# A ring of 20 places instead of 18 for streamed expert weights, five experts unrolled

### What is the reference?

```python
def moe(h, w_router, b_router, w_up, b_up, w_down, b_down):
    t = h.reshape(B * L, D)
    logits = (t @ w_router + b_router).astype(jnp.float32)
    top_val, top_idx = lax.top_k(logits, TOP_K)
    top_w = jax.nn.softmax(top_val, axis=-1)
    gates = jnp.einsum('nk,nke->ne', top_w, jax.nn.one_hot(top_idx, N_EXPERTS, dtype=jnp.float32))
    out = jnp.zeros((B * L, D), jnp.float32)
    for e in range(N_EXPERTS):
        u = t @ w_up[e] + b_up[e]
        glu = jnp.minimum(u[:, 0::2], SWIGLU_LIMIT)
        lin = jnp.clip(u[:, 1::2], -SWIGLU_LIMIT, SWIGLU_LIMIT)
        a = glu * jax.nn.sigmoid(SWIGLU_ALPHA * glu) * (lin + 1.0)
        out = out + gates[:, e:e + 1] * (a @ w_down[e] + b_down[e])
    return out
```

### What was edited?

The ring gets 20 places, and chunk c of the expert at position e lies in place (12e + c) mod 20. Sixty chunks are three turns, so five experts are unrolled. Each place has a home: a region of the large tile, a slot of the mixer's ring, or the room in the constants. For the two more places the context's tokens get a tile of their own (they shared two regions with the latent tokens, interleaved), one more region is allotted, the down projection's bias leaves the context's space for a small tile, in four groups of 32 partitions, and the scratch of the software DMA is halved. The order in which the first 20 chunks are loaded is new.

```diff
-PLACE = [0, 1, 6, 8, 9, 10, 7, 2, 3, 4, 5, 11, 12, 13, 14]
+PLACE = [6, 8, 9, 10, 0, 1, 7, 2, 3, 4, 5, 11, 12, 13, 14, 15]
-RING, GROUP, CHUNKS = 18, 6, 12
+RING, CHUNKS, TURN = 20, 12, 5
+HOME = [15, "room", 12, 13, 14, 11, 1, "ring4", "ring5", "ring6", "ring7", 4,
+        "ring0", "ring1", "ring2", "ring3", 2, 3, 7, 5]
 def place(e, c):
-    return GROUP * ((2 * e + 1 + c // GROUP) % 3) + c % GROUP
+    return (CHUNKS * e + c) % RING
...
-        xT = region(0, 2).rearrange("p (k t) -> p k t", k=KT)
-        xres, xctx = xT[:, :, 0:T], xT[:, :, T:2 * T]
+        xT = region(0, 2).rearrange("p (r k t) -> p r k t", r=2, k=KT)
+        xres, xctx = xT[:, 0], xT[:, 1]
...
-        bdn = xctx[0:32, 0:4, :]
+        bdn = adar
...
-            for q in range(4):
-                sp.dma_start(xT[:, 2 * q:2 * q + 2, :],
-                             xt[2 * q:2 * q + 2].rearrange("k p t -> p k t")).then_inc(sem(f"x_loaded{q}"), 16)
+            for q in range(2):
+                for r in range(2):
+                    sp.dma_start(xT[:, r, 4 * q:4 * q + 4, :],
+                                 xt[:, r, 4 * q:4 * q + 4]).then_inc(sem(f"x_loaded{q}"), 16)
...
+            chunk(0, 0, place(0, 0))
             sp.wait_ge(sem("z_mm"), KT)
-            chunk(0, 11, place(0, 11))
+            chunk(0, 1, place(0, 1))
+            sp.wait_ge(sem("act_ready"), 1)
+            for c in range(2, 6):
+                chunk(0, c, place(0, c))
+            sp.wait_ge(sem("unit_done"), 4 * 15)
+            chunk(0, 6, place(0, 6))
             for c in range(7, 11):
                 sp.wait_ge(sem("unit_done"), 4 * 15 + c - 6)
                 chunk(0, c, place(0, c))
-            sp.wait_ge(sem("act_ready"), 1)
-            for c in range(3):
-                chunk(0, c, place(0, c))
-            chunk(1, 5, place(1, 5))
-            for c in range(3, 7):
-                if c == 6:
-                    sp.wait_ge(sem("bup_split"), 5)
-                    chunk(1, 3, place(1, 3))
-                sp.wait_ge(sem("unit_done"), 4 * 16 + c - 2)
-                chunk(0, c, place(0, c))
+            sp.wait_ge(sem("bup_split"), 5)
+            chunk(0, 11, place(0, 11))
+            for c in range(4):
+                sp.wait_ge(sem("unit_done"), 4 * 16 + c + 1)
+                chunk(1, c, place(1, c))
+            sp.wait_ge(sem("evac_hyo"), 4)
+            chunk(1, 6, place(1, 6))
             sp.wait_ge(sem("tok_turned"), 4)
-            for c in (1, 2):
+            for c in (4, 5):
                 chunk(1, c, place(1, c))
             sp.wait_ge(sem("route_mm"), routed("turned_gate"))
             sp.wait_ge(sem("list_ready"), 4)
-            for c in (4, 0):
-                chunk(1, c, place(1, c))
+            chunk(1, 7, place(1, 7))
...
+            def behind(e, s, q, part):
+                for c in part:
+                    back = (c + CHUNKS - RING) // CHUNKS
+                    freed = (c + CHUNKS - RING) % CHUNKS
+                    if c in (part[0], 8):
+                        at = q + (back - 1)
+                        last = sp.value_load(lasts[0:1, at:at + 1] if isinstance(q, int) else
+                                             lasts[0:1, bass.ds(at, 1)], min_val=0, max_val=MAXI - 2)
                     if freed < KT:
                         sp.wait_ge(sem("up_used"), KT * last + (freed + 1))
                     else:
                         sp.wait_ge(sem("down_used"), 4 * last + (freed - KT + 1))
-                    chunk(e, c, place(place_e, c))
+                    chunk(e, c, place(s, c))
-            group(1, 1, 0, 1)
-            with sp.Fori(0, E - 4, 3) as m:
-                for s in range(2, 5):
-                    e = expert_at(m + s)
-                    group(e, 0, m + (s - 2), s)
-                    group(e, 1, m + (s - 1), s)
+            behind(1, 1, 1, range(8, CHUNKS))
+            with sp.Fori(0, E - 1 - TURN, TURN) as m:
+                for s in range(2, 2 + TURN):
+                    behind(expert_at(m + s), s, m + s, range(CHUNKS))
...
             for t in range(TT):
-                last = pe.transpose(bank[2][0:32, t * P:t * P + P], gate_[:, t, :], ident)
+                for g in range(0, P, 32):
+                    last = mm(bank[2][g:g + 32, t * P:t * P + P], gate_[:, t, :], ident, start=True, stop=True)
...
-            for part in ((0, 6), (6, E // 3)):
+            for part in ((0, 3), (3, E // TURN)):
                 with pe.Fori(*part) as m:
-                    for s in range(3):
+                    for s in range(TURN):
                         expert(m, s)
...
-                    pe.wait_ge(sem("bdn_loaded"), 16)
+                    pe.wait_ge(sem("bdn_loaded"), 64)
...
-            po.dma_start(bdn, bdown.rearrange("e (k n) -> e k n", n=256)).then_inc(sem("bdn_loaded"), 16)
+            for g in range(4):
+                po.dma_start(bdn[32 * g:32 * g + 32, :],
+                             bdown[:, g * 256:g * 256 + 256]).then_inc(sem("bdn_loaded"), 16)
...
-    nc = bacc.Bacc("TRN2", target_bir_lowering=False, num_devices=1, dynamic_dma_scratch_size=8192)
+    nc = bacc.Bacc("TRN2", target_bir_lowering=False, num_devices=1, dynamic_dma_scratch_size=4096)
```

More of the change, by code:

```diff
@@ L65 @@
 PARTS = [(0, 0), (1, 0), (0, 1), (1, 1)]
-PLACE = [0, 1, 6, 8, 9, 10, 7, 2, 3, 4, 5, 11, 12, 13, 14]
+PLACE = [6, 8, 9, 10, 0, 1, 7, 2, 3, 4, 5, 11, 12, 13, 14, 15]
 REGIONS = len(PLACE)
 ROUTE = ["count", "place", "seat", "turned_pos", "start", "list", "turned_gate", "itempos", "itemgate"]
-RING, GROUP, CHUNKS = 18, 6, 12
+RING, CHUNKS, TURN = 20, 12, 5
+HOME = [15, "room", 12, 13, 14, 11, 1, "ring4", "ring5", "ring6", "ring7", 4,
+        "ring0", "ring1", "ring2", "ring3", 2, 3, 7, 5]
 def place(e, c):
-    return GROUP * ((2 * e + 1 + c // GROUP) % 3) + c % GROUP
+    return (CHUNKS * e + c) % RING
 def turn_of(e, c):
-    return (2 * e + 1 + c // GROUP + 2) // 3
+    return (CHUNKS * e + c) // RING + 1
 def columns(parts):
@@ L122, in build_program @@
         con = mem[:, (REGIONS + 8) * 2048:]
-        chunks = mem[:, (REGIONS + 9 - RING) * 2048:(REGIONS + 9) * 2048]
         vec = sb("vec", [P, NVEC])
@@ L146, in region, with tile, place_loaded @@
             return regions[:, at:at + n, :].rearrange("p r n -> p (r n)")
[L148 to L154, removed]
+        def tile(where):
+            home = HOME[where]
+            if home == "room":
+                at = REGIONS + 8
+            elif isinstance(home, str):
+                at = REGIONS + int(home[4])
+            else:
+                at = PLACE.index(home)
+            return mem[:, at * 2048:at * 2048 + 2048]
+        def place_loaded(where):
+            home = HOME[where]
+            if isinstance(home, str) and home != "room":
+                return sem(f"ring_loaded{home[4]}"), 8 + (int(home[4]) < 4)
+            return sem(f"chunk_loaded{where}"), 0
         def routed(step):
@@ L251, in build_program @@
         brt = kcx[0:1, 1, 0:32]
-        gateT = kcx[0:32, 1, 0:T]
+        gateT = kcx[:, 1, 0:T]
         posT = kcx[0:64, 1, 256:256 + T]
@@ L272, in build_program @@
         parts = R3[:, 1792:2048]
-        bdn = xctx[0:32, 0:4, :]
-        zero = region(7)[0:32, 0:256].bitcast(BF16)
+        bdn = adar
+        zero = region(9)[0:32, 0:256].bitcast(BF16)
         def squared(base, k):
@@ L331, in chunk @@
                     "a p n -> (a p) n")
-                sp.dma_start(chunks[:, where * 2048:where * 2048 + 2048],
+                sp.dma_start(tile(where),
                              src).then_inc(place_loaded(where)[0], 16)
+            chunk(0, 0, place(0, 0))
             sp.wait_ge(sem("z_mm"), KT)
-            chunk(0, 11, place(0, 11))
+            chunk(0, 1, place(0, 1))
[4 more added lines that the diff above has]
+            chunk(0, 6, place(0, 6))
             for c in range(7, 11):
@@ L805, in _ @@
             for t in range(TT):
-                last = mm(half(2, 1)[:, t * MAXI:t * MAXI + MAXI], gateT[:, t * P:t * P + P], TQ[0:E, :],
+                last = mm(half(2, 1)[:, t * MAXI:t * MAXI + MAXI], gateT[0:E, t * P:t * P + P], TQ[0:E, :],
                           start=True, stop=True)
@@ L819, in weights @@
                 loaded_sem, before = place_loaded(place(s, c))
-                pe.wait_ge(loaded_sem, 32 * m + 16 * (before + turn_of(s, c)))
-                return chunks[:, place(s, c) * 2048:place(s, c) * 2048 + 2048]
+                pe.wait_ge(loaded_sem, 48 * m + 16 * (before + turn_of(s, c)))
+                return tile(place(s, c))
             def up(i, first, m, s):
@@ L844, in up @@
                 last.then_inc(sem("turned"), 1)
-            edge = [pe.alloc_register(f"edge{n}") for n in range(5)]
+            edge = [pe.alloc_register(f"edge{n}") for n in range(TURN + 2)]
             def load_edge(m, n):
-                pe.reg_mov(edge[n], pe.value_load(bounds[0:1, bass.ds(3 * m + n, 1)], min_val=min(n, 1),
```

(28 more changed lines are left out.)

### What does the profiler show before the change?

One profiled execution on the slowest core, in us unless ns is written; L12 is line 12 of the kernel. 1 busy time (PEld: TensorE's weight loads), 2 busy tenths in 40 slices (PEclk: granted clock), 3 DMA queues, 4 the chain that ended last, 5 costly groups with the idle time before them and its releaser, 6 DMA issues.

```text
span 1484.0 us, 29853 instructions
## 1 busy us (share of the span) xinstructions
PE 1319.1 (89%) x11432; PEld 694.0 (47%) x11433; DVE 366.4 (25%) x986; ACT 264.5 (18%) x462; POOL 24.6 (2%) x17
## 2 busy tenths in 40 slices
PE   7999999999999999999999887877988869777766
PEld 3788777788888633343433332322323313221212
DVE  5400234821302322222222221211221212111113
ACT  3000932111200221212111111111111111110011
POOL 1000000000030000000000000000000000000000
PEclk9999999999999899999999988988889989897877
DMA  9721345535256587969999999999999999999996
GB/s 353 310 89 57 131 181 199 202 110 198 102 194 244 231 346 286 411 255 424 420 422 420 421 422 422 422 422 422 422 421 421 422 422 422 422 422 422 421 421 250
DMA packets 68791, 482.50 MB, mean 325 GB/s; under 512 B 7660, under 2 KB 9037, under 8 KB 10734
## 3 DMA queue, kind: packets, MB, share of 16 engines
q1 hardware_dynamic: 68236, 480.32, 79.8%
q10 hardware_dynamic: 386, 1.32, 0.3%
q0 software_dynamic: 128, 0.26, 0.1%
HBM read 480.82 MB, written 1.05 MB: 325 GB/s over the span
## 4 chain that ended last, share of the span: by engine, by line
PE 59%; DMA 17%; SPq 11%; DVE 6%; issue 3%; ACT 3%; DVEq 0%; ACTq 0%
DMA mem<-in_wexp 16%; PE bank L829 16%; PE bank L418 15%; SPq L332 10%; PE bank L864 9%; PE bank L428 5%; PE bank L781 3%; PE bank L843 1%; PE bank L761 1%; PE bank L669 1%; DVE mem L1575 1%; DVE mem L1579 1%; DVE mem L1570 1%; PE bank L873 1%; PE bank L436 1%
## 5 line engine op out<-in xcount | busy, mean ns | idle before, releaser
L829 PE MATMUL bank<-mem 128*32 128x512 f32 x3264 | 431.5, 664 | 99.4 <-DMA mem<-in_wexp 97.2
L829 PEld LDWEIGHTS bank<-mem 128*32 128x32 f32 x3264 | 97.4, 115 | 396.4 <-DMA mem<-in_wexp 218.9
L418 PE MATMUL bank<-mem 128*128 128x256 f32 x1280 | 280.7, 380 | 1.7 <-DVE mem L1238 1.7
L418 PEld LDWEIGHTS bank<-mem 128*128 128x128 f32 x1280 | 242.1, 190 | 38.2 <-issue 6.1
L864 PE MATMUL bank<-mem 128*32 128x256 f32 x3264 | 203.1, 384 | 12.4 <-DMA mem<-in_wexp 12.0
L1569 DVE TENSOR_SCALAR mem<-bank 128x256 f32<-128x256 f32 x51 | 21.7, 425 | 489.2 <-PE bank L829 489.2
L864 PEld LDWEIGHTS bank<-mem 128*32 128x32 f32 x3264 | 90.6, 109 | 103.0 <-issue 42.5
L1119 ACT ACTIVATE mem<-mem 128x256 f32<-128x256 f32 x51 | 21.3, 417 | 441.2 <-DVE mem L1569 441.2
L1119 ACT ACT_TABLE_LOAD x51 | 65.4, 1283 | 44.4 <-issue 44.0
L781 PE MATMUL bank<-mem 32*128 32x256 f32 x832 | 59.6, 399 | 12.7 <-ACT mem L1126 10.1
L428 PE MATMUL bank<-mem 128*128 128x256 f32 x320 | 69.7, 379 | 0.0
(11 more groups left out here) (280 smaller groups left out, 823.3 us busy)
## 6 DMA issues: line engine op xcount, KB each, us to landing
mem<-in_wexp SPq DMA_DIRECT2D x384, 1024.0 KB, 25.8
mem<-in_wmix SPq DMA_DIRECT2D x68, 1024.0 KB, 6.0
mem<-in_xt SPq DMA_DIRECT2D x4, 512.0 KB, 7.2
mem<-in_window SPq DMA_DIRECT2D x1, 1024.0 KB, 12.4
out_t<-mem SPq DMA_DIRECT2D x8, 128.0 KB, 1.8
mem<-in_cons SPq DMA_DIRECT2D x1, 882.0 KB, 5.0
mem<-in_bup ACTq DMA_DIRECT2D x3, 256.0 KB, 7.3
mem<-in_hw SPq DMA_DIRECT2D x1, 512.0 KB, 10.6
```

The costliest lines, as they stand in the source:

```text
L418: last = mm(half(j, m), w[:, k, m * P:m * P + P], rhs[:, k, :], start=(k == 0), stop=(k == KT - 1))
L829: last = mm(bank[0][32 * q:32 * q + 32, :], xe[:, k % 2, k // 2, :], w[:, q * 512:q * 512 + 512], start=False, stop=(k == KT - 1))
```

### How fast was the old version?

| what | us |
| --- | --- |
| median of 3 runs | 1487.73 |
| lowest, highest | 1486.52, 1487.76 |
| the profiled execution's own time | 1485.87 |
| its span in the trace | 1484.0 |

### What happened to the run time?

Run time went up by 1.2%.

The change made the kernel slower: 1506.28 us median of 4 runs (1505.06 to 1507.38) against 1487.35 us before. The ratio is 1.0125, with a 95% interval of 1.0113 to 1.0138. The profiled execution took 1505.06 us, with a span of 1503.2 us: 19.2 us more than the 1484.0 us of before.

What follows compares the result with a forecast made beforehand. The prediction took the transfer of 384 MiB of expert weights to bound the kernel. It summed 1487.7 - 5.0 (two more places) + 0.3 (small costs) = 1483.0 us, between 1480.0 and 1486.8.

Steps and rivals of the forecast that it cites:

- fewer turns of the loop: In the experts' loop: fewer turns are off the path, so the sum has no term for them.
- the strongest way to lose: Larger unrolled program: engines wait 1.5 us for instructions at about six turns, adding 9 us, for 1492 us; slower: 0.09.
- no such stop at turns of three: At the loop's turns before the change: the rows show no 1.5 us wait for instructions.
- the stream of 384 MiB: Expert weights' transfer bounds the kernel, full at 422 GB/s from 680 us to its end, 2.485 us a chunk.
- the last wait for a place: Before 680 us: whichever wait was last, each later landing comes 5.0 us earlier and the span's end follows.
- The gain of two places: In the ring: chunks issue two further ahead, filling 7 us of holes with two transfers, 5.0 us saved.
- the larger wait for the context and the latent tokens: At the start: first squares wait for 1 MiB instead of 0.5 MiB, at most 1 us, probably hidden.
- The eight products for the gate: Before the first expert: they replace two transposes (0.54 us), costing at most about 0.5 us more.

### Why was the prediction wrong?

The forecast was 4.4 us faster; the kernel became 18.9 us slower. The main cause is code, not data. TensorE's turn of the experts' loop, three experts before and five after, grew from 1119 to 1865 instructions, and each of the four jumps back to its head then waited for instructions: gaps of 7.6, 5.4, 5.5 and 6.2 us at 684, 848, 1140 and 1277 us, and two shorter ones behind the first two, 3.0 and 2.5 us. Inside each of these gaps the trace has a transfer of code. With the same 20 places and the loop written out straight the kernel took 1488.8 us instead of 1506.3 us, and with the unrolling alone changed from three to six in the old ring it took 1502.6 us instead of 1487.2 us.

**The step that failed.** The prediction held that fewer turns of the loop were off the path, so its sum had no term for code. It named code only as the strongest way to lose, with a chance of 0.09 for any slowdown: six stops of 1.5 us, 9 us, for 1492 us, and set against it that "the rows show no such stop at turns of three". That no stop was seen at three says nothing of five. In the kernel before the body stayed in place and was not fetched again: its instruction queue moved 33 blocks of 16 KiB, the changed one 76, and both programs run the same work. The size of one stop was off too: the first jump back cost 14.2 us, and 1.5 us was a guess from no row.

The Trainium skill, in "Runtime: NRT & Kernel Launch", section "Instruction fetch mechanics", says that code comes in blocks of 16 KiB or 256 instructions, that TensorE's instruction memory holds 2048 instructions, and that a taken branch to a target outside the current window of two blocks waits for a fetch. The block size agrees with the trace (1.25 MB in 76 packets), and so does the stall at the jump back from a turn of 1865 instructions. Two figures do not agree, and there the measurement decides: by the 2048 a turn of 1865 would still fit, and by the window of two blocks a turn of 1119 would have stalled too, where the kernel before spent 0.5 us on such waits in all. The same section's remark that kernels prefer full unrolling where possible agrees only in part: the straight loops had no stop, but in the ring of 18 the straight code took 4.3 us more than the loop.

**Why one stop weighs so much.** The prediction was right that the stream of 384 MiB sets the end, that it is full from 680 us on, and that the last wait for a place before it decides. It did not draw the other half of that: at this point TensorE still sets when places come free, and there is almost no slack. The first turn of five ends at 684 us, just there. The sixth expert's chunks came free about 17 us later than before, 14.2 us by the jump back and 2.8 us by a later start, and the stream, 2.0 chunks ahead at 662 us, was 4.0 chunks behind at 720 us and 4.8 at 760 us. Those 4.8 chunks, 11.9 us, are the 17 us less the 5.0 us that two more places are worth. What is lost there is never regained, as every later chunk queues behind it. The later three jumps back opened no such hole: the DMA share stayed at 1.01 to 1.02 in the windows around them, as the stream was already what TensorE waited for.

**What the 19.2 us of span consist of**, by the chunks of 1 MiB still to come and 2.485 us a chunk: 4.0 chunks at 720 us are 9.9 us, already less the 5.0 us that the two places gave; 0.8 chunks more by 760 us are 2.0 us, as the sixth expert's last chunks came free late too (the DMA share was 0.71 in 740:745); 1.2 chunks more by 1400 us are 3.0 us at 420 to 421 GB/s instead of 422; and 4.3 us are an uneven end. Had all the DMA engines finished together, the 12.7 chunks left at 1450 us would have been in at 1481.6 us, but the last byte landed at 1486.8 us; before, this difference was 0.9 us. The last two terms were not in the prediction at all. That they come with the code is seen only as a pattern over seven profiles: kernels that fetched 67 to 76 blocks of code ended 4.1 to 5.2 us uneven, those that fetched 28 to 33 ended 0.9 to 1.4 us uneven. That a block holds back the one DMA engine that carries it is a guess that no run tested.

**The gain of two places was real.** The prediction took 5.0 us, two chunks of 2.485 us, from the two more places. Every kernel with 20 places had 320.0 chunks to come at 662 us, where those with 18 had 322.0. With the code written out straight in both, the ring of 20 took 1488.83 us and the ring of 18 1491.65 us, 2.8 us apart; with the turn cut to 1145 instructions by leaving out later column groups of three products, 1485.61 and 1488.63 us, 3.0 us apart.

**The loss at the start was put too small.** The prediction gave the larger wait for the context and the latent tokens at most 1 us, "probably hidden". In this kernel it was neither. In the chains of waits the first squares began at 11.07 us in the kernel after and 8.89 us before, and the delay went through the whole mixer: the first expert began at 518.32 instead of 515.25 us. The eight products for the gate took 1.01 us instead of 0.54 us, as forecast. These are the rows, of the kernel before and of the one after:

```profile
2.92 5.95 DMA mem<-in_xt
8.89 0.64 ACT mem L919
```

```profile
3.41 7.64 DMA mem<-in_xt
11.07 0.64 ACT mem L937
```

Two other profiles with the new loads had those squares at 9.71 and 11.48 us, three others with the old ones at 8.5 to 8.8 us, so this loss varies from 0.9 to 3 us between executions. An estimate from both: 5.0 us less some 2 to 2.5 us would be the 2.8 and 3.0 us that the two pairs of kernels measured. The profiles, one of each kernel, scatter around that: with the code written out straight the ring of 20 began its first expert 0.1 us later than the ring of 18 and was 2.5 chunks ahead at 700 us; with the shorter turn it began 3.4 us later and was 0.6 chunks ahead. The share of the new loads in this was not tried by itself.

### What carries over to other kernels?

Unrolling a loop further is not free, even where the turns that it saves cost nothing: count the instructions of one turn, compare the packets of the instruction queue before and after, and place any jump back that must wait for code where the engine has slack. A larger ring may force a longer period of unrolling, and its gain holds only if the code of a period still fits. Here no kernel that computes the whole layer was faster than the one before: the ring of 20 written out straight took 1488.8 us against 1487.3 us. Only with results left out, and a body of 1145 instructions by it, was the ring of 20 faster (1485.6 us). A body as short that leaves nothing out was not tried. Where a stream turns from waiting for places to running full, a stop of the engine that frees them is paid almost one for one, and the DMA share just before and after that point shows how near it is.

### What did the hardware show beyond that?

- TensorE re-ran loops of 1119 and 1145 instructions without fetching their code again in each turn, and fetched loops of 1865 and 2238 instructions anew in every turn. Where between 1145 and 1865 the limit lies is open.
- A jump back to code no longer held stopped TensorE for 5.3 to 7.6 us, in all seven cases (four with turns of five experts, three with turns of six). In each the block of code began to move only 2.5 to 3.3 us after the last product, and TensorE's next product came 1.8 to 2.3 us after the block had landed; the block itself took some 1.1 us, so most of a stop was not its transfer. What those other stretches are is open.
- At the first stop of the turn of five the granted clock fell to 0.50, so the products behind it ran slower: 3.6 us on 64 products.
- A block of 16 KiB took about 1.0 to 1.1 us beside the full stream; two that moved at the same time took 1.7 and 2.2 us. From 760 us to 1475 us the kernels without a loop fetched 34 and 35 blocks and the kernel after 41, where the kernel before fetched 7; with that went 2 to 3 us less progress of the stream and an end 3 to 4 us more uneven.
- Four column groups of 32 cost the time of one: with three groups of four left out, a half down projection took 2.09 us instead of 1.96 us.
